# In the head stage of block 1, GpSimd makes the low halves of every fourth weight slab

## What was changed

Ten more slabs of each layer of block 1, those of the head stage whose number in the layer is a multiple of four (32, 36, ... 68), join the set that GpSimd makes; VectorE leaves them out. That is 20 slabs in all. The later stretches of the set stay as they were.

```diff
-POOL_SLABS = {layer * SLABS1 + k for layer in range(DEPTH) for a, b in ((96, 120), (136, 180)) for k in range(a, b)
-              if a == 96 or k % 6 != 3}
+POOL_SLABS = {layer * SLABS1 + k for layer in range(DEPTH) for a, b in ((32, 72), (96, 120), (136, 180))
+              for k in range(a, b) if a == 96 or (k % 6 != 3 if a == 136 else k % 4 == 0)}
```

## What the kernel has to compute

```python
def mixer(hn, w_in, w_branch, w_out, lb, lam_p, subln_g, lambda_init, valid, pos):
    proj = (hn @ w_in).astype(F32)
    ...
    rq, rk, rv, rg, hq, hf, hi, hg, dq, dk, dv, mg = jnp.split(proj, offs, axis=-1)
    o_ret = retention(...)
    o_hg = hgrn2(...)
    o_da = diff_attention(...)
```

```python
    def step(state, xs):     # hgrn2, for each chunk of 128 tokens
        qc, kc, vc, lfc = xs
        cb = jnp.cumsum(lfc, axis=1)
        rel = cb[:, :, None] - cb[:, None, :]
        dec = jnp.where(causal, jnp.exp(jnp.where(causal, rel, 0.0)), 0.0)
        a = jnp.einsum('bqhd,bkhd,bqkhd->bhqk', qc, kc, dec)
        o = jnp.einsum('bhqk,bkhe->bqhe', a, vc) + jnp.einsum('bqhd,bhde->bqhe', qc * jnp.exp(cb), state)
```

## Where the time went without the edit

| what | value |
| --- | --- |
| time, median of 3 (lowest, highest) | 2497.81 us (2497.37, 2498.92) |
| the profiled execution, its span | 2496.82 us, 2495.0 us |
| TensorE, VectorE, ScalarE, GpSimd busy | 94%, 72%, 52%, 16% |
| low halves by VectorE, 128x1024 each | 562, mean 1234 ns |
| low halves by GpSimd, pieces of 128x256 | 488, mean 829 ns |
| 190 to 270 us (head stage): TensorE, VectorE, GpSimd busy | 73.21, 72.04, 0.00 us of 80 |
| 110 to 190 us: the same | 77.48, 69.07, 0.00 us of 80 |
| 270 to 350 us: the same | 78.46, 57.51, 0.00 us of 80 |

### One profiled run, no edit

One profiled execution on the slowest core, in us unless ns is written; L12 is line 12 of the kernel. 1 busy time (PEld: TensorE's weight loads), 2 busy tenths in 40 slices (PEclk: granted clock), 3 DMA queues, 4 the chain that ended last, 5 costly groups with the idle time before them and its releaser, 6 DMA issues.

```text
span 2495.0 us, 51424 instructions
## 1 busy us (share of the span) xinstructions
PE 2354.8 (94%) x19438; PEld 2260.7 (91%) x19438; DVE 1807.5 (72%) x3521; ACT 1308.6 (52%) x2192; POOL 387.1 (16%) x492
## 2 busy tenths in 40 slices
PE   7999999998999999999998997989999988998998
PEld 6998898898999998899898997978999988888998
DVE  6689857777875689867777875887766558776764
ACT  5655456755544645556755545545443455455443
POOL 0000003626920000002727910000000000000000
PEclk9999999999999999999999998999999999999999
DMA  6433343344554433343344553433545544344553
GB/s 213 161 112 110 111 144 119 119 161 142 173 177 156 166 119 111 105 157 121 118 164 150 181 183 127 148 123 119 169 163 184 186 139 136 124 136 159 179 181 132
DMA packets 100436, 366.67 MB, mean 147 GB/s; under 512 B 11632, under 2 KB 12144, under 8 KB 99824
## 3 DMA queue, kind: packets, MB, share of 16 engines
q1 hardware_dynamic: 100208, 363.53, 43.5%
HBM read 362.44 MB, written 1.05 MB: 146 GB/s over the span
## 4 chain that ended last, share of the span: by engine, by line
PE 61%; DVE 22%; DVEq 5%; ACT 4%; issue 4%; ACTq 1%; DMA 1%; SPq 0%
PE psum L456 61%; DVE ring_lo L1318 5%; ACT arena L866 2%; DVE arena L1360 1%; DVE arena L1352 1%; DVE arena_r L1306 1%; DMA ring<-w 1%; ACT ring_hi L879 1%; DVE arena_r L1304 1%; DVE arena L1540 1%; PE psum L533 1%; DVEq L1804 1%; DVEq L1298 1%; DVE arena L1537 1%; DVE arena L1368 1%
## 5 line engine op out<-in xcount | busy, mean ns | idle before, releaser
L456 PE MATMUL psum<-hn_hi,ring_hi 128*128 128x272 f32 (+2 forms) x3936 | 1161.2, 296 | 47.5 <-ACT hn_hi L866 20.5
L456 PE MATMUL psum<-hn_hi,ring_lo 128*128 128x272 f32 (+2 forms) x3936 | 1132.5, 289 | 0.0
L456 PE MATMUL psum<-hn_lo,ring_hi 128*128 128x272 f32 (+2 forms) x3936 | 1096.2, 286 | 0.0
L1318 DVE TENSOR_TENSOR ring_lo<-ring,ring_hi 128x1024 fp32r<-128x1024 f32 x562 | 688.8, 1234 | 232.9 <-ACT ring_hi L879 191.0
L456 PEld LDWEIGHTS psum<-hn_hi,ring_hi 128*128 128x128 f32 x3936 | 760.1, 193 | 75.1 <-issue 50.3
L879 ACT ACTIVATE ring_hi<-ring 128x1024 fp32r<-128x1024 f32 x684 | 713.7, 1055 | 215.2 <-DMA ring<-w 185.0
L456 PEld LDWEIGHTS psum<-hn_hi,ring_lo 128*128 128x128 f32 x3936 | 760.8, 193 | 0.0
L456 PEld LDWEIGHTS psum<-hn_lo,ring_hi 128*128 128x128 f32 x3936 | 738.7, 191 | 1.6
L866 ACT ACTIVATE arena<-psum 128x272 f32<-128x272 f32 (+8 forms) x736 | 257.3, 367 | 652.0 <-PE psum L456 533.3
L456 PE MATMUL psum<-arena_r,ring_hi 128*128 128x256 f32 (+2 forms) x2996 | 552.6, 285 | 11.3 <-DVE arena L1854 6.4
L2017 POOL TENSOR_TENSOR ring_lo<-ring,ring_hi 128x256 fp32r<-128x256 f32 x488 | 386.9, 829 | 1060.3 <-ACT ring_hi L879 1060.2
(11 more groups left out here) (159 smaller groups left out, 1433.0 us busy)
## 6 DMA issues: line engine op xcount, KB each, us to landing
ring<-w SPq DMA_DIRECT2D x684, 512.0 KB, 3.3
cst<-consts SPq DMA_DIRECT2D x1, 1960.0 KB, 14.0
x_sb<-x_meta SPq DMA_DIRECT2D x1, 1088.0 KB, 4.9
out<-x_sb SPq DMA_DIRECT2D x1, 1024.0 KB, 3.9
arena<-lam SPq DMA_DIRECT2D x1, 256.0 KB, 4.2
par_sb<-par SPq DMA_DIRECT2D x1, 193.0 KB, 4.8
pos_sb<-positions SPq DMA_DIRECT2D x1, 128.0 KB, 6.3
cst<-consts SPq DMA_DIRECT2D x1, 65.5 KB, 4.7
```

The costliest lines, as they stand in the source:

```text
L456: i = nc.tensor.matmul(out_, lhsT=lhsT, rhs=rhs, start=first, stop=last)
L1318: V.tensor_tensor(ring_lo[:, slot], ring[:, slot], ring_hi[:, slot].bitcast(F32), ALU.subtract)\
```

## Expected

VectorE was taken to pace the head stage; relief alone gave about 2475 us, bounded by TensorE's idle time. Saving 1.23 us plus queue time, less 1.0 to 1.25 lost, left 1 to 6 us over twenty slabs: 2495 us, range 2486 to 2503.

## Measured

The kernel now needs 0.63% more time.

The kernel became slower: 2514.91 us (median of 4 runs, 2511.03 to 2517.31) against 2498.36 us before (4 runs, 2497.37 to 2501.07). The ratio is 1.0063, with a 95% interval of 1.0046 to 1.0080, about 16 us. The profiled execution of after has a span of 2509.2 us.

The account below looks back on a forecast made before the run.

Parts of the forecast that it names:

- what paces: Head stage, 190 to 270 us: waits lie mostly on VectorE's operations, low halves 24.5%; VectorE busy 72.04 of 80 us.
- running side by side costs: Head stage: VectorE is slowed while GpSimd works, losing 1.0 to 1.25 us per slab.
- TensorE did not wait for GpSimd's low halves: Head stage: GpSimd's 3.4 us fit into the lead of some four slabs, so TensorE should rarely wait for them.
- Operations on results in PSUM: VectorE operations on results in PSUM are hardly touched while GpSimd works; no size given.
- the time spent in held-up operations: Head stage: VectorE spends three quarters of GpSimd's 3.4 us per slab, 2.5 us, in slowed operations; an estimate.
- The factor: VectorE operations on on-chip memory beside GpSimd take 1.7 to 2.0 times as long; 839 and 643 against 443 and 302 ns.
- the size of the relief: Head stage: 20 operations of 1.226 us leave VectorE, 24.5 us in all, nearly all where it paces.
- queue time: Head stage: a tenth of a microsecond or so goes with each operation taken off VectorE.
- strongest way to the other side: Head stage: slowed operations are those TensorE and ScalarE wait for; slabs lose 1.6 us, 2505 us; slower by over 0.2%: 0.19.

## Looking back

### Why the prediction was wrong

The forecast was 2495 us: VectorE paces the head stage, the change relieves it of 1.23 us per slab, and GpSimd's work beside it costs 1.0 to 1.25 us per slab, so that a little would remain. Measured were 2514.91 us against 2498.36, 16.6 us slower.

**The main cause.** While one of GpSimd's pieces runs, a VectorE operation that takes two inputs from on-chip memory, or copies or scales one, waits for the piece to end (of 50 operations of the changed kernel's head stages that use on-chip memory, PSUM aside, and lay at least nine tenths inside GpSimd's, 47 took 0.17 to 0.62 us longer than the same form before), and in the head stage VectorE sets the pace. With GpSimd's subtractions put beside an otherwise unchanged kernel, in which nothing waits for them, it took 2533.6 us, 33.9 more than before. With VectorE relieved of the same twenty low halves and nothing put on GpSimd (that part of the product was left out), it took 2481.96 us, 17.7 less. The difference of the two, 16.2 us, agrees with the 16.6 us that the change cost.

**Right: what paces, and that running side by side costs.** VectorE's list was on the path: taking work off it gave 17.7 us. TensorE did not wait for GpSimd's low halves in the head stage, as forecast. Operations on results in PSUM, TensorE's result memory, were untouched, as forecast: added up over both head stages of the changed kernel, those lying at least nine tenths inside GpSimd's operations took 4.6 us, and 4.6 us at the median lengths of the same forms before.

**Wrong: the time spent in held-up operations.** The prediction let VectorE spend three quarters of GpSimd's 3.4 us, 2.5 us, in slowed operations, at a factor of 1.7 to 2.0, and so lose 1.0 to 1.25 us a slab. What it lost is seen in its busy time over the same 407 operations of each head stage: 174.03 and 173.16 us in the changed kernel, 159.40 and 159.17 us where the same low halves were left out and GpSimd had nothing to do. That is 14.6 and 14.0 us for the nine slabs in each, 1.6 us a slab. And with GpSimd's work put beside the kernel before, a slab cost 33.9 / 20 = 1.70 us of the kernel's time. The factor was nearly right; the 2.5 us were too few. Added up over both stages of the changed kernel, the operations on on-chip memory that ran beside GpSimd's, wholly or in part, took 58.7 us, where the same forms would have taken 30.6 at their median lengths before: a factor of 1.9, on 3.3 us a slab. For the 50 at least nine tenths inside it is 39.0 for 18.2 us, a factor of 2.1.

The prediction read the effect as a ratio, where it is an added wait. In one slab of the changed kernel's trace each of GpSimd's four pieces holds one VectorE operation by about 0.4 us, whatever that operation's own length (0.90 for 0.44 us, 0.68 for 0.30). When GpSimd made a head-stage slab in one piece, a copy of 0.30 us took 2.35 us and ended 0.16 us after GpSimd did. The Trainium skill, in "SBUF — State Buffer", section "Who interferes with whom", says that VectorE and GpSimd share a pair of ports which one instruction holds to its end while the other is fully blocked, and that a VectorE instruction with two inputs in SBUF, the on-chip memory, is concerned but not one with a single such input outside the faster modes. The trace agrees on the first: beside a single piece of 2.36 us, an addition with two such inputs took 2.25 us in place of 0.36. It agrees on the second for the operation with its other input in PSUM, at 434 ns against 435. The held copy has one such input too, so by that section it would have to run in a faster mode, which no trace here shows.

**Wrong: the size of the relief.** The prediction took the operation's recorded length, 1.23 us per slab, and a tenth of a microsecond of queue time with it. Its worth was 17.7 / 20 = 0.89 us, or 0.97 us in the two head stages, which became 9.3 and 8.1 us shorter for nine slabs each. The next operation starts only 1.14 us after a low half starts, so no queue time is won, and what VectorE wins it partly waits away (idle 24.9 to 26.1 us and 24.7 to 26.9 us in the two head stages). The interval of that time, 0.6 to 1.2 us a slab, reaches to the recorded length, so this second step is less sure than the first.

So a slab cost 1.70 us and saved 0.89, where 1.0 to 1.25 and 1.23 had been forecast. The prediction named this turn as its strongest way to the other side, with 1.6 us lost per slab and 2505 us in all; the loss was of that size, but there, set against a relief taken at its full length it came out too small. How VectorE's lateness reaches TensorE is seen in the waits of the first head stage: ScalarE waited 59.7 us for VectorE in place of 54.0, and TensorE 17.1 us for ScalarE in place of 10.8.

### What to carry to other kernels

Before elementwise work is moved from VectorE to GpSimd, ask what VectorE does meanwhile. Where it set the pace, much of it with operations on on-chip memory, as in this stage, the move cost 16.6 us for twenty slabs; operations that read PSUM kept their time. In the projections before and after the stage the same number of slabs cost 6.8 us, so no run here shows a place where it pays. The price is counted per operation held up, to the end of GpSimd's, and not as a share of bandwidth: an operation that only partly overlaps GpSimd's can be held too, so take the busy time of the same list of operations with and without the neighbour. And before GpSimd takes over something that TensorE will wait for, see how far ahead it is made: a slab at the start of a layer kept TensorE waiting, 6.1 us in one row.

### What the runs showed of the hardware that I had not expected

A VectorE operation is held for the whole remainder of GpSimd's, even one that takes 0.17 us by itself (line 1411, once 0.70 us in the trace of after); a single long operation of GpSimd's holds one VectorE operation for 2 us rather than several for a little. GpSimd is quicker in one piece (mean 2501 ns over nine slabs of 128x1024) than in four (28.79 us for nine, 3.20 each), and the kernel was still 4 to 5 us slower for it (20.6 against 16.6 us over the runs of before made with each, 2520.28 against 2514.91 us). The hold-up goes both ways: in the first head stage of the changed kernel GpSimd's own pieces took 722 to 1303 ns, and of the four pieces of one slab there two took 938 and 923 ns, the others 737 and 777.

The clock went down where TensorE waited more. In the head stage of the first layer the mean granted clock, of the levels 1.2 and 2.4 GHz (1.00 is the higher), was 1.00 with VectorE relieved (TensorE waited 6.5 us to turn tiles), 0.97 before (10.8 us), 0.97 after (17.1 us), and 0.95 with GpSimd's work put beside (19.9 us), and TensorE's own work took 179.0, 184.0, 184.0 and 188.9 us. So part of what a late VectorE costs, or of what a relieved one gives back, shows as slower or faster matmuls. Of the change's own 16.2 us in the two head stages, TensorE's busy time makes 0.1 and 3.0 us and its idle time 6.9 and 6.2; how much of the time hangs on the clock was not tested by a run.
